# A transformer layer with product-key experts: norms moved behind transposes and projections, and four changes in the expert stage

## What was changed

The norms of the third and fourth projection are no longer applied to the rows: the rows (times the gain) are transposed and projected as they are, and the factor goes into the norm of the queries, the exponent of the gates, the gelu, and one scaling of the second tile's rows on ScalarE. The two halves of a key name are looked up in one pass. Routing pieces stand further apart. ScalarE makes three of four one-hot groups from 32 to 55 too, where it made one of three. Twelve half rows of the first tile are added between the end of the dots and the last one-hot groups.

```diff
 def on_act(q):
     if q < NWG:
         return q % 4 != 3
-    return q < 2 * NWG - QT // GT and q % 3 == 0
+    return q < 2 * NWG - QT // GT and q % 4 != 3
-PIECES = {n: p for p, n in enumerate([8, 11, 14, 18, 21, 25, 30, 35, 40] + [45 + 35 * i // 6 for i in range(12)])}
-GATES_AT = {42: 0, 112: 1}
+PIECES = {n: p for p, n in enumerate([8, 12, 16, 20, 26, 31, 36, 41, 46] + [51 + 11 * i // 2 for i in range(12)])}
+GATES_AT = {50: 0, 114: 1}
+V_FIRST = 12
+V_TILE = [0] * V_FIRST
+for _ in range(TT * SLOTS - V_FIRST):
+    V_TILE.append(int((V_TILE.count(1) + 1) * (SLOTS - V_FIRST) <= (V_TILE.count(0) + 1 - V_FIRST) * SLOTS))
...
# ScalarE
             store_keys(3)
-            square_rows(2, 3, hh)
-            root_rows(2)
-            store_rowsT_hi(2, 2)
+            store_rowsT_hi(2, 2, 0, 8)
+            square_rows(2, 3, hh[:, :, 3 * CW:4 * CW])
+            store_rowsT_hi(2, 2, 8, KT)
...
-            square_chunk(C_MQ, 5)
+            root_rows(2)
+            square_chunk(C_MQ, 5, rr[:, 2, :])
...
-            for i in range(4):
-                square_rows(3, i, ffn_junk)
+            square_rows(3, 0, stage)
+            square_rows(3, 1, stage)
+            store_rowsT(3, hT, None, 0, 8)
+            square_rows(3, 2, stage)
+            store_rowsT(3, hT, None, 8, KT)
+            square_rows(3, 3, stage)
             root_rows(3)
-            store_rowsT(3, hT, None)
...
                 nc.scalar.activation(gate[:, t * PH:(t + 1) * PH, :], gate[:, t * PH:(t + 1) * PH, :],
-                                     ACT.Exp).then_inc(gexp, 1)
+                                     ACT.Exp, scale=rr[:, 3, t:t + 1]).then_inc(gexp, 1)
...
+                if g == AHEAD + 2:
+                    nc.scalar.activation(hh[:, 1, :], hh[:, 1, :], ACT.Copy, scale=rr[:, 3, 1:2]).then_inc(hh1_scaled, 1)
# VectorE
-            sum_squares(2)
-            norm(2, xa, hh)
             u = first_unit(C_MQ)
             split_w(u + 3, u + 4)
             store_rowsT_lo(2, 2)
+            sum_squares(2)
             split_w(u + 4, u + 11)
-            norm_chunk(0, 5, ST_MQ)
+            invert(2)
+            norm_chunk(0, 5, ST_MQ, rr[:, 2, :])
...
+                if c == C_MO + 3:
+                    store_rowsT(3, hT, None, 0, 8)
                 add_chunk(c, col)
...
-            norm(3, hh, hh)
-            store_rowsT(3, hT, None)
+            store_rowsT(3, hT, None, 8, KT)
+            sum_squares(3)
+            invert(3)
+            dve.wait_ge(ffn_rows, 8)
...
-                for half, (pf, key) in enumerate(((af, e0), (bfl, e1))):
-                    st.link(V.tensor_tensor(eq[:, 0:n, :], pf[:, 0:n]..., iota..., ALU.is_equal))
-                    for e in range(nh):
-                        st.mark(V.tensor_tensor(eq[:, e * 16:(e + 1) * 16, :], ..., tif[:, e, half, :]..., ALU.mult))
-                    st.settle()
-                    st.link(V.tensor_reduce(key[:, 0:n], eq[:, 0:n, :], AX.X, ALU.add))
+                st.link(V.tensor_tensor(eq[:, 0:2 * n, :], pf[:, 0:2 * n]..., iota..., ALU.is_equal))
+                st.link(V.tensor_tensor(picks, picks, names..., ALU.mult))
+                st.link(V.tensor_reduce(ek..., eq[:, 0:2 * n, :], AX.X, ALU.add))
...
+            dve.wait_ge(weighted, 3)
+            for n in range(2):
+                add_gathered(n)
             weigh(1, 2)
+            for n in range(2, 4):
+                add_gathered(n)
             for q in range(2 * NWG - QT // GT, 2 * NWG):
                 make_hot(q)
+                add_gathered(q - 2 * NWG + V_FIRST)
             dve.wait_ge(weighted, 4)
-            for n in range(TT * SLOTS):
+            for n in range(V_FIRST, TT * SLOTS):
# TensorE
             def transpose_rows(n, src, k0, k1):
-                if k0 == 0:
+                if k0 == 0 and n < 2:
                     pe.wait_ge(norm_ready, 2 * n + 2)
                 for k in range(k0, k1):
+                    if n >= 2 and k % 4 == 0:
+                        pe.wait_ge(x1_ready if n == 2 else ffn_rows, k // 2 + 2)
...
-            transpose_rows(2, hh, 0, KT)
+            transpose_rows(2, xa, 0, KT)
...
             for c in range(C_MO, C_MO + 4):
                 units(c, 0, 2, 0, 2)
-            transpose_rows(3, hh, 0, KT)
+                if c > C_MO:
+                    transpose_rows(3, hh, 4 * (c - C_MO - 1), 4 * (c - C_MO))
+            transpose_rows(3, hh, 12, KT)
```

More of the change, by code:

```diff
@@ L70, in hots_before @@
     return sum(on_act(i) == act for i in range(q))
-PIECES = {n: p for p, n in enumerate([8, 11, 14, 18, 21, 25, 30, 35, 40] + [45 + 35 * i // 6 for i in range(12)])}
-GATES_AT = {42: 0, 112: 1}
+PIECES = {n: p for p, n in enumerate([8, 12, 16, 20, 26, 31, 36, 41, 46] + [51 + 11 * i // 2 for i in range(12)])}
[4 more added lines that the diff above has]
+    V_TILE.append(int((V_TILE.count(1) + 1) * (SLOTS - V_FIRST) <= (V_TILE.count(0) + 1 - V_FIRST) * SLOTS))
+V_SLOT = [V_TILE[:n].count(t) for n, t in enumerate(V_TILE)]
 def direct(n):
@@ L173, in build @@
         tif = flat_att[:, 64:128].rearrange("p (t h k) -> p t h k", h=2, k=TOPK)
[L174 to L177, removed]
+        pf = flat_att[:, 128:192]
+        ek = flat_att[:, 192:256].rearrange("p (e h k) -> p e h k", h=2, k=TOPK)
         tmp = flat_att[:, 256:768].rearrange("p (q k) -> p q k", k=NKEY)
@@ L180, in build @@
         tmp2 = qs[:, :, :]
-        eq = vs[:, :, :, :].rearrange("p a b c -> p (a b c)").rearrange("p (j a) -> p j a", a=TOPK)
+        eq = flat_att[:, 256:1280].rearrange("p (j a) -> p j a", a=TOPK)
         ti = sb("top_idx", [P, 4, TOPK], u32)
         pos = sb("top_pos", [P, TT, TOPK], u32)
-        pab = sb("pos_ab", [P, 2, TT * TOPK], u32)
+        pab = sb("pos_ab", [P, 2, 2, TOPK], u32)
         gsum = sb("gate_sum", [P, TT * PH])
@@ L268, in build @@
         x_again = sem("x_again")
+        ffn_rows, hh1_scaled = sem("ffn_rows"), sem("hh1_scaled")
         x1_ready, keys_T, keys_stored = sem("x1_ready"), sem("keys_T"), sem("keys_stored")
@@ L415, in _ @@
             for t in range(TT):
-                sp.wait_ge(vgathered, TT * (SLOTS - 1) + t + 1)
+                sp.wait_ge(vgathered, max(n for n in range(TT * SLOTS) if V_TILE[n] == t) + 1)
                 sp.dma_start(out[0, t * P:(t + 1) * P, 0:GCOLS], xa[:, t, 0:GCOLS]).then_inc(stored, 16)
@@ L467, in _ @@
                     pool.wait_ge(dotted, direct(last + 1))
-                c = n % TT * SLOTS + n // TT
+                c = V_TILE[n] * SLOTS + V_SLOT[n]
                 gather(vgath[n % NVG], v_halves, half_idx[:, c:c + 1], vg_ready[n % NVG])
@@ L509, in square_rows @@
                     act.wait_ge(x1_ready, 8 * (n - 2) + 2 * i + t + 1)
-                    nc.scalar.activation(junk[:, t, i * CW:(i + 1) * CW], xa[:, t, i * CW:(i + 1) * CW], ACT.Square,
+                    if n == 3 and i:
+                        act.wait_ge(chunk_ss, 8 + 2 * (i - 1) + t + 1)
+                    nc.scalar.activation(junk[:, t, :], xa[:, t, i * CW:(i + 1) * CW], ACT.Square,
                                          accum_out=ssc[:, n - 2, t, i:i + 1]).then_inc(chunk_ss, 1)
@@ L517, in root_rows, with store_rowsT_hi @@
                                          scale=1.0 / D).then_inc(norm_rms, 1)
-            def store_rowsT_hi(n, gain):
-                for k in range(KT):
+            def store_rowsT_hi(n, gain, k0=0, k1=KT):
+                for k in range(k0, k1):
                     if k % 2 == 0:
@@ L525, in store_rowsT_hi, with store_rowsT @@
                                          scale=gains[:, gain, k:k + 1]).then_inc(rows_hi, 1)
-            def store_rowsT(n, dst, gain):
-                for k in range(KT):
+            def store_rowsT(n, dst, gain, k0=0, k1=KT):
+                for k in range(k0, k1):
                     if k // 2 % 2 == 0:
@@ L536, in store_rowsT, with square_chunk @@
                                          scale=1.0 if gain is None else gains[:, gain, k:k + 1]).then_inc(rowsT_act, 1)
-            def square_chunk(c, s):
+            def square_chunk(c, s, scales=None):
                 for t in range(TT):
@@ L543, in square_chunk @@
                         act.wait_ge(ssq_ready, 2 * (s - 1) + t + 1)
-                    nc.scalar.activation(sq[:, t, :], ps[:, 2 * (c % 2) + t, :], ACT.Square).then_inc(sq_ready, 1)
+                    if scales is not None:
+                        act.wait_ge(norm_ready, 2 * 2 + t + 1)
+                    nc.scalar.activation(sq[:, t, :], ps[:, 2 * (c % 2) + t, :], ACT.Square,
+                                         scale=1.0 if scales is None else scales[:, t:t + 1]).then_inc(sq_ready, 1)
                     act.wait_ge(ssq_ready, 2 * s + t + 1)
@@ L718, in _ @@
                     store_keys(c - C_OUT - 1)
-                    square_rows(2, c - C_OUT - 1, hh)
+                    square_rows(2, c - C_OUT - 1, hh[:, :, (c - C_OUT - 1) * CW:(c - C_OUT) * CW])
                 split_w(u + 8, u + 12)
             store_keys(3)
```

(73 more changed lines are left out.)

## The computation

```python
def _rms(x, g):
    return x * rsqrt(mean(x * x, -1) + EPS) * g

x = x + mixer(_rms(x, ln_mix_g))           # attention and retention, then a projection (w_out)
h = _rms(x, ln_mem_g)                      # third norm of the kernel (n = 2)
q = _rms((h @ w_mq).reshape(..., 4, 128), q_g)
x = x + cross_attention(q, mem) @ w_mo     # 256 memory tokens
h = _rms(x, ln_ffn_g)                      # fourth norm (n = 3)
q = (h @ w_q).reshape(b, s, 8, 2, 128)     # 8 heads, two half queries
sc = einsum('bshpd,hpkd->bshpk', q, sub_keys)
s_top, i_top = top_k(sc, 16)               # of 128 keys, for each half
cand = s_top[..., 0, :, None] + s_top[..., 1, None, :]
s_fin, pos = top_k(cand, 16)               # of 256 pairs
e_idx = i_top[0][pos // 16] * 128 + i_top[1][pos % 16]
gate = softmax(s_fin)
act = einsum('tkd,td->tk', peer_u[e_idx], h)     # 128 experts a token
out = x + einsum('tk,tkd->td', gate * gelu(act), peer_v[e_idx])
```

## The kernel as it stood

| | us |
|---|---|
| three runs, median | 2126.12 (2121.34 to 2127.64) |
| the profiled execution: its time | 2122.54 |
| its span | 2120.7 |
| first matmul of the last projection but one (w_mo) to first dot | 844.9 to 946.1 |
| last dot ends | 1597.6 |
| VectorE, one dot | 2.20 |
| VectorE, one one-hot group at 1521 us | 0.60 + 1.03 |
| VectorE, naming one head's experts at 965 us | 5.3 |

### Its profile

The page is one execution under the profiler, slowest core; times in us unless marked ns, Lnnn a source line. Parts: engine busy times, 40 slices in busy tenths (PEclk is TensorE's granted clock), DMA queues, the critical chain, the costliest instruction groups (busy, mean ns, idle before and its releaser), DMA issues.

```text
span 2120.7 us, 20563 instructions
## 1 busy us (share of the span) xinstructions
PE 1728.1 (81%) x7557; PEld 1401.4 (66%) x7557; DVE 1502.0 (71%) x2113; ACT 726.9 (34%) x1279; POOL 725.2 (34%) x528
## 2 busy tenths in 40 slices
PE   7999999999999998899688852342427999999970
PEld 6888877888888877787677742332325666666650
DVE  5556354554566655489999989999997666666678
ACT  5444445555554545201232237884431000000000
POOL 0000000000000000055566777767565445444456
PEclk9999899999999998999899985555558999999995
DMA  7555444655665554299999999999897999999999
GB/s 251 197 180 179 140 155 143 222 184 197 191 226 191 188 198 141 78 398 372 372 411 420 420 421 422 421 412 420 323 399 276 409 410 407 408 410 409 409 383 339
DMA packets 183636, 643.24 MB, mean 303 GB/s; under 512 B 21090, under 2 KB 21746, under 8 KB 149874
## 3 DMA queue, kind: packets, MB, share of 16 engines
q0 software_dynamic: 74944, 408.45, 48.0%
q1 hardware_dynamic: 108418, 233.42, 31.4%
q10 hardware_dynamic: 176, 0.07, 0.0%
HBM read 639.80 MB, written 2.10 MB: 303 GB/s over the span
## 4 chain that ended last, share of the span: by engine, by line
PE 43%; DMA 21%; DVE 21%; POOL 6%; ACT 5%; issue 3%; DVEq 0%; ACTq 0%; POOLq 0%
PE ps L1401 35%; DMA late<-in_peer_v,rope 18%; DVE late L1279 10%; POOL late L437 6%; PE ps L1617 3%; DVE resid L1362 2%; DMA late<-in_peer_u,mask 2%; PE ps L1656 1%; ACT att L839 1%; PE ps L1423 1%; ACT stage L839 1%; PE ps L1434 1%; ACT normed L795 1%; ACT att L846 1%; DVE att L1329 1%
## 5 line engine op out<-in xcount | busy, mean ns | idle before, releaser
L1401 PE MATMUL ps<-weight_parts,rowsT_parts 128*128 128x512 f32 x3264 | 755.0, 392 | 1.4 <-DVE rowsT_parts L1143 1.4
L1401 PEld LDWEIGHTS ps<-weight_parts,rowsT_parts 128*128 128x128 f32 x3264 | 611.4, 188 | 128.7 <-DVE rowsT_parts L1143 1.8
L891 DVE TENSOR_TENSOR weight_parts<-weight_ring,weight_parts 128x1024 fp32r<-128x1024 f32 x272 | 331.1, 1225 | 336.6 <-ACT weight_parts L485 335.8
L1703 PE MATMUL ps<-normed,late 128*128 128x512 f32 x1024 | 439.8, 593 | 0.7 <-ACT late L814 0.7
L485 ACT ACTIVATE weight_parts<-weight_ring 128x1024 fp32r<-128x1024 f32 x272 | 286.9, 1060 | 370.8 <-PE ps L1401 370.2
L1703 PEld LDWEIGHTS ps<-normed,late 128*128 128x128 f32 x1024 | 302.7, 296 | 137.3 <-ACT late L814 0.9
L1279 DVE CUSTOM_DVE_ANT_0 late<-late,normed 128x2048 f32<-128x2048 f32 x159 | 357.9, 2286 | 8.8 <-DMA late<-in_peer_u,expert_idx 5.5
L437 POOL DMA_INDIRECT late<-in_peer_v,rope x256 | 263.1, 1028 | 261.7 <-DVE resid L1362 238.6
L437 POOL DMA_INDIRECT late<-in_peer_u,expert_idx x128 | 211.0, 1648 | 245.9 <-DVEq L1219 114.8
L437 POOL DMA_INDIRECT late<-in_peer_u,mask x128 | 243.6, 1903 | 94.1 <-DVE tri L1279 58.2
L1362 DVE SCALAR_TENSOR_TENSOR resid<-late,tri,resid 128x1024 f32<-128x1024 f32 x128 | 164.5, 1285 | 89.9 <-DMA late<-in_peer_v,rope 89.8
(11 more groups left out here) (235 smaller groups left out, 1271.1 us busy)
## 6 DMA issues: line engine op xcount, KB each, us to landing
weight_ring<-in_w_in SPq DMA_DIRECT2D x88, 1024.0 KB, 5.0
normed<-in_peer_v SPq DMA_DIRECT2D x128, 512.0 KB, 6.8
weight_ring<-in_w_out SPq DMA_DIRECT2D x16, 1024.0 KB, 5.1
weight_ring<-in_w_peer_q SPq DMA_DIRECT2D x13, 1024.0 KB, 5.6
weight_ring<-in_w_mkv SPq DMA_DIRECT2D x8, 1024.0 KB, 5.0
weight_ring<-in_w_fox_up SPq DMA_DIRECT2D x8, 1024.0 KB, 5.0
weight_ring<-in_w_ret_up SPq DMA_DIRECT2D x8, 1024.0 KB, 5.0
weight_ring<-in_w_mq SPq DMA_DIRECT2D x4, 1024.0 KB, 5.2
```

Of the source, the lines that this page charges most:

```text
L891: V.tensor_tensor(ws[:, 1, n % NRING], raw[:, n // 2 % NRING, n % 2 * KU:(n % 2 + 1) * KU], ws_hi[:, n % NRING], ALU.subtract).then_inc(lo ...
L1401: ins = T.matmul(ps[:, 2 * par + t, :], hTs[:, rp, k0 + KU * i + kk, t * P:(t + 1) * P], ws[:, wp, n % NRING, kk, :], start=i == 0 and kk ...
L1703: ins = T.matmul(ps[:, 2 * t + b, :], wide0[:, i // 64, :, i % 64] if t == 0 else wide1[:, :, i], vdense[i % NVD][:, b * CW:(b + 1) * CW], ...
```

## Forecast, written ahead of the run

TensorE bounds to about 940 us, then row gathers with VectorE, from 1620 us TensorE's dense matmuls beside half-row gathers. 8 + 6 - 2 + 4 = 16 us off 2126, 2 more for the first routing: 2108 us, range 2090 to 2122.

## Timing with the edit

About level: a run takes 0.45% less time than it did.

| | before | after |
|---|---|---|
| median of 7 runs, us | 2125.28 (2121.34 to 2130.27) | 2115.64 (2113.30 to 2119.61) |
| ratio, 95% interval | | 0.9955 (0.9940 to 0.9971) |
| span of the profiled execution, us | 2120.7 | 2113.1 |

What follows compares the result with a forecast made beforehand.

Steps and rivals of the forecast that it cites:

- The norms: Third and fourth norms, between projection matmuls and transposes: 4 us saved at each, 8 us in all.
- the first routing: At the first routing, 2 us more saved, added to the sum of the other terms.
- Lookup and spacing: Shorter key lookup on VectorE, about 1 us a piece, and fuller gathers before 1040 us: 6 us gained together.
- ScalarE's share: One-hot groups: VectorE loses ten groups, 16 us, but waits for what ScalarE fills; 2 us lost.
- The early half rows: Twelve adds between the last one-hot groups: dense start 13 us later, tail 17 us shorter, 4 us gained.
- the risk on the other side: ScalarE's chain slower than counted, early adds waiting for gathers, each 15 us more: about 2138 us; chance of slower 0.07.

## Review

### Why the prediction was right in direction and twice too large

**The main cause.** The kernel won 15.3 us up to dot 208 of the 256 (where the second tile's weights begin to be made) and gave 5.7 back behind it: 4.8 to VectorE's waits for ScalarE's one-hot groups, and 0.9 to the early half rows. With both of these put back the kernel took 2105.71 us, ratio 0.9918 to the kernel before, against 2115.64 us and 0.9955 for the full change. The forecast was 18 us off, 2126 to 2108.

**The norms: forecast 8 us and 2 for the first routing, measured 9.2 and 0.** The norms were read as waits in the chain, 6 us each, of which 4 would go. In the profile after, the step from the projection w_out to the projection w_mq of the memory queries is 5.2 us shorter, and that from the first matmul of w_mo (the projection behind the cross-attention) to the expert queries 5.5. From the first matmul of w_mq to that of w_mo it takes 1.4 us more: the squares of the projected rows now wait for the factor, and it is multiplied into the head sums, 0.24 us for each tile. From the first query matmul to the ninth dot, the first behind a routing piece, both kernels take 67.7 us, so the 2 us for the first routing did not come: that piece takes 5.4 us in both, and starts when TensorE has its scores. With the norms alone moved, the stretch from w_out's end to the ninth dot is 8.7 us shorter (9.2 with the full change) and the kernel took 2114.22 us, ratio 0.9956.

**The lead of the norms lasts to the end, as the sum took for granted.** Earlier dots meet transfers at 420 GB/s. These limit how fast rows come, and the earlier start moved them as a whole: with the norms alone moved the stretch from the ninth dot to dot 208 takes 516.1 us, in the kernel before 516.7.

**Lookup and spacing: forecast 6 us, measured 6.1, from the ninth dot to dot 208.** A name piece of two heads takes 4.6 us (three operations of 1.24 us and small ones) where it took 5.3, so it saves 0.7 us and not the 1 us of the forecast. (The table of the profile before calls those 5.3 us one head's; they are two heads'.) What the stretch shows is the rate of the transfers, here in the kernel before, with the norms alone moved, and after the full change:

```profile
990.00:1040.00 50.00, 34.81 (x228) 31.21 (x227) 48.90 (x114) 10.78 (x22) 27.95 (x18) 0.83 0.87 333
...
990.00:1040.00 50.00, 33.47 (x251) 30.80 (x249) 48.62 (x110) 12.76 (x22) 29.57 (x19) 0.86 0.89 354
...
990.00:1040.00 50.00, 44.25 (x316) 40.10 (x316) 49.01 (x112) 15.02 (x30) 29.70 (x21) 0.91 0.92 368
```

Over the six windows of 50 us from 940 to 1240 us the full change moves some 2.5 MB more than the norms alone (410 GB/s against 402), which at 421 GB/s is 6 us, an estimate that agrees with the 6.1 us measured. With the norms, lookup and spacing and nothing else the stretch takes 510.0 us, with the norms alone 516.1; which of the two gives how much wasn't tried. The forecast's 6 us had no working behind them, so that they fit this closely is luck; the mechanism, fuller transfers before 1040 us, was right.

**ScalarE's share: forecast 2 us lost, measured 4.8 lost.** The mechanism was right, the size was not. VectorE lost ten groups of 1.63 us, 16 us, and waited 18.4 us at four of its own for what ScalarE fills at 17.9 us in four groups. The forecast's own numbers gave more than the 2 us that it put down: 70 us on ScalarE against 48 on VectorE for the first sixteen groups are 22 us of waits, less 16 us of work taken off, 6 us lost. It also left out a second wait behind the first: while VectorE stood, it set no row buffers free, and GpSimd issued no gather. At one of these places GpSimd waited 11.7 us for a dot, up to 1506.9 (at most 8.1 us in the kernel before), and VectorE in turn spent 3.2 us waiting for rows where it was 1.2. The window shows it, first in the kernel before and then in the kernel after (length, busy us of PE, PEld, DVE, ACT and POOL, granted clock, DMA share, GB/s):

```profile
1500.00:1560.00 60.00, 22.20 (x89) 19.55 (x89) 59.31 (x79) 25.78 (x68) 36.36 (x20) 0.50 0.87 337
...
1500.00:1560.00 60.00, 21.88 (x89) 19.34 (x89) 52.89 (x54) 42.60 (x117) 38.86 (x19) 0.51 0.77 307
```

Transfers moved 307 GB/s instead of 337, in 1503 to 1509 us nothing at all, and VectorE was busy for 52.9 of 60 us instead of 59.3. With the old share put back in the full change the stretch from dot 208 to the last dot fell from 139.5 to 134.9 us, and the kernel took 2107.39 us. With VectorE's own groups set later instead, the waits for groups fell from 18.4 to 8.1 us, the stretch to 131.0 and the time to 2111.55.

**The early half rows: forecast 4 us gained, measured 0.9 lost.** This is the step of the prediction that failed, the term with the wrong sign. The forecast was 13 us of delay for the dense start and 17 saved in the tail. The runs show a delay of 18.4 us (36.9 behind the last dot instead of 18.5), 2.1 us more for the dense matmuls themselves (441.3 us from the first start to the last, 439.2 before), which start at the lower clock, and a tail shorter by 19.6. The tail gave more than forecast, for one half row takes 1.64 us there and not 1.4. The delay was the miss: the forecast counted twelve adds of 1.3 us, less what would overlap. It left out that the first four wait for their landings, which it had named only as the risk on the other side. First the start of the first one-hot group behind the last dot in the kernel before, then the same stretch in the kernel after:

```profile
1599.69 0.69 DVE L1325 TENSOR_TENSOR att<-head_q,iota 128x512 f32<-128x512 f32 x1 [0.80 <-ACT mask L801]
...
1588.99 1.28 DVE L1389 SCALAR_TENSOR_TENSOR resid<-late,tri,resid 128x1024 f32<-128x1024 f32 x1
...
1591.07 1.28 DVE L1389 SCALAR_TENSOR_TENSOR resid<-late,tri,resid 128x1024 f32<-128x1024 f32 x1 [0.80 <-DMA late<-in_peer_v,rope]
...
1597.38 1.28 DVE L1389 SCALAR_TENSOR_TENSOR resid<-late,tri,resid 128x1024 f32<-128x1024 f32 x1 [4.71 <-DMA late<-in_peer_v,rope]
...
1600.37 1.28 DVE L1389 SCALAR_TENSOR_TENSOR resid<-late,tri,resid 128x1024 f32<-128x1024 f32 x1 [1.71 <-DMA late<-in_peer_v,rope]
1601.58 0.68 DVE L1352 TENSOR_TENSOR att<-head_q,iota 128x512 f32<-128x512 f32 x1
```

The brackets hold the idle time before and its releaser. The first one-hot group starts 12.5 us behind the last dot, where it was 2.1, and 7.2 us of it is waiting. The eight adds between the groups take the other 8 us of the delay. And why did the order not pay at all? Between the last dot and the dense matmuls the transfers run low, since the dense rows have four buffers and their matmuls have not begun. The early adds made this gap longer and did not fill it. In the kernel before, whose dense matmuls start at 1616.0, and then in the kernel after, where they start at 1625.9:

```profile
1610.00:1620.00 10.00, 7.91 (x37) 6.00 (x37) 10.00 (x20) 2.39 (x4) 4.45 (x1) 1.00 0.14 54
1620.00:1630.00 10.00, 10.00 (x25) 6.84 (x24) 3.38 (x4) 0.00 (x0) 8.04 (x7) 1.00 0.84 275
...
1610.00:1620.00 10.00, 7.29 (x29) 6.11 (x28) 10.00 (x24) 2.22 (x4) 4.57 (x4) 0.50 0.63 209
1620.00:1630.00 10.00, 8.28 (x21) 5.42 (x22) 10.00 (x14) 1.36 (x3) 6.64 (x3) 0.50 0.35 107
```

Dense stage and half rows together use 409 GB/s, as much as in the kernel before. A half row taken before the stage frees transfers only if the dense rows do not wait for it; that is argued from these windows, for no run filled the gap. The Trainium skill's page "DMA: Bandwidth & Descriptors", section "Issuing engines are not separate DMA queues", says that transfers begun by different engines run on the same 16 DMA engines and interleave. The trace agrees: SyncE's dense loads and GpSimd's gathers make 409 GB/s together, at a DMA share of 1.03. Without the early adds last dot to end took 523.2 us in the kernel before and 523.6, 523.3 and 522.8 in three more; with twelve of them 524.1, 525.0 and 526.5; with eight, the four ahead of the groups left out, 522.0. So the 4 us of gain are not there, and by the means of these kernels the twelve adds cost 2 us; the 0.9 us of the single pair is within what executions differ by. By whole times the two can't be told apart: the full change without any early adds took 2113.63 us, ratio 0.9942 (0.9919 to 0.9965), and with them 0.9955 (0.9940 to 0.9971).

### What to carry to other kernels

Price an offload by the pace of the engine that takes the work and by the waits of the one that gives it, over the stretch between two fixed points of the schedule: here 16 us came off the limiting engine, and 18.4 us of waits came in, because its own share stands in order between the other's. A wait in the chain that a norm makes can be moved behind a linear operation: here 5.2 and 5.5 us went of 6 each, less 1.4 us where the factor is applied, and the lead lasted even through a stretch that transfers limit. Work set early into a gap must be ready when the gap comes; otherwise it holds back what starts the next stage.

### What the runs showed of the hardware

The clock was not expected to matter behind the dots. In the kernel before, the last eight one-hot groups follow each other in 1.8 us, the granted clock in 1610 to 1620 us is 1.00 (2.4 GHz) with TensorE busy for 7.9 us, and the dense matmuls start at it. With an add between two groups the period is 2.8 us, and the clock stays at 0.50 (1.2 GHz) in 1610 to 1630 us, with TensorE busy for 7.3 and 8.3 of each 10 us, and so into the dense stage. The dense matmuls took 2.1 us more from first to last start there (441.3 against 439.2), and 440.6, 441.6 and 442.0 us in three more kernels with early adds, 439.3, 439.2 and 439.2 in three without. The mean granted clock of the first 8 us of the dense stage accounts for it: 0.72, 0.82, 0.69 and 0.63 in the four with early adds, 1.00 in the four without. As work at 0.50 takes twice its time at 1.00, that is 2.2, 1.4, 2.5 and 3.0 us lost (an estimate from these clocks), where 2.1, 1.4, 2.4 and 2.8 were measured. The Trainium skill's page "TensorE: Matmul & The Clock Gate", section "What's actually happening", says that the array's clock is gated by how busy TensorE has been recently, with half and full rate as its states; these rows agree.

The unchanged first part, up to the end of w_out, ended between 787.1 and 794.1 us in eight profiled executions. That is nearly as much as the largest single part of this change, 9.2 us, and a reason to compare stages and not ends.
